# Down weights of five expert pairs loaded as 128 whole lines per chunk instead of 256 half lines

### What is the reference?

```
def hierarchical_moe(h, ..., w_gate, w_up, w_down):      # 16 experts, D = 1024, FF = 512
    ...                                                   # routing: comb_dense (tokens x 16)
    for e in range(N_EXPERTS):
        a = jax.nn.silu(hf @ w_gate[e]) * (hf @ w_up[e])
        y = y + comb_dense[:, e:e + 1] * (a @ w_down[e])
```

### What was edited?

For pairs 2 to 6 (`WHOLE`) the four down units become units ("rows", p, kt), kt = 0 to 3: 128 lines of each of the pair's two experts, all 1024 columns, so that a partition takes one run of 4 KB. All four are loaded together, behind the gu units of expert 2p+2 and ahead of those of expert 2p+3. `down_rows` makes the products in the order of before (column half, then the four blocks of 128 lines, then the two experts), so each of the four units is read in both halves, and is given free in the second. A new semaphore, `rows_spent`, counts them (five steps a pair: one at the end of the first half, for ACT, and one per unit in the second). `used_up` tells SP which semaphore frees a unit. To have a semaphore left, several small ones of the early stages are merged (`consts_set`, `early_T`, `small_exp`, `gains_in`) and one without a waiter goes. The path for overflowing experts keeps its old units.

```diff
+WHOLE = range(2, PAIRS - 1)
...
-        if n >= lag:
+        if n >= lag and (n - lag) // 2 not in WHOLE:
             out += [("down", n - lag, j) for j in range(2)]
+        elif n >= lag and n % 2 == 0:
+            out += [("rows", (n - lag) // 2, kt) for kt in range(4)]
...
+SINGLE = [u for u in UNITS if u[0] != "rows"]
+FAST = len(SINGLE)
+ROWS_OF_PAIR = 5
...
+        def used_up(u):
+            kind, n, j = UNITS[u]
+            if kind == "rows":
+                return rows_spent, ROWS_OF_PAIR * WHOLE.index(n) + 1 + j + 1
+            return spent, SINGLE.index((kind, n, j)) + 1
...
-                if what == "down":
+                if what == "rows":
+                    src = a["w_exp_down"][0, 2 * n + c % 2][P * j:P * j + P, :]
+                elif what == "down":
...
-                    sp.wait_ge(spent, chunks[at - RAWX] // 2 + 1)
+                    sp.wait_ge(*used_up(chunks[at - RAWX] // 2))
...
-            def y_hi(p, src, weights, units):
+            def y_hi(p, src, weights, done, units):
                 act.wait_ge(s_("combs_ready"), weights)
-                act.wait_ge(spent, units)
+                act.wait_ge(done, units)
...
+            def down_rows(dst, p, half):
+                for kt in range(4):
+                    slot, times = fill_of("rows", p, kt)
+                    pe.wait_ge(*landed(slot, times))
+                    for i in range(2):
+                        mm = pe.matmul(dst[row_half[i], :], aT[:, kt, row_half[i]], HOMES[2 * slot + i][0][:, 512 * half:512 * half + 512],
+                                       start=(kt == 0), stop=(kt == 3), skip_group_check=True)
+                    if half or kt == 3:
+                        mm.then_inc(rows_spent, 1)
...
-                    for j in range(2):
-                        down(bank[1], j, fill_of("down", n - 2, j))
+                    if p in WHOLE:
+                        down_rows(bank[1], p, n % 2)
+                    else:
+                        for j in range(2):
+                            down(bank[1], j, fill_of("down", n - 2, j))
```

More of the change, by code:

```diff
@@ L487, in _ @@
                 else:
-                    sp.wait_ge(spent, chunks[at - RAWX] // 2 + 1)
+                    sp.wait_ge(*used_up(chunks[at - RAWX] // 2))
                 load_chunk(slot, c, UNITS)
-            sp.wait_ge(spent, chunks[max(at for at in range(len(chunks)) if at % RAWX == FIN_SLOT)] // 2 + 1)
-            sp.dma_start(g_fin, a["g_final"].partition_broadcast(P)).then_inc(s_("gfinal_in"), 16)
+            sp.wait_ge(*used_up(chunks[max(at for at in range(len(chunks)) if at % RAWX == FIN_SLOT)] // 2))
+            sp.dma_start(g_fin, a["g_final"].partition_broadcast(P)).then_inc(s_("gains_in"), 16)
             sp.wait_ge(s_("overflow_ready"), 1)
@@ L494, in _ @@
             with sp.If(over > 0):
-                sp.wait_ge(spent, PASS)
+                sp.wait_ge(spent, FAST)
                 with sp.Fori(0, ROUNDS) as r:
                     for c in range(2 * PASS):
-                        sp.wait_ge(spent, r * PASS + PASS + c // 2 - RAWG // 2 + 1)
+                        sp.wait_ge(spent, r * PASS + FAST + c // 2 - RAWG // 2 + 1)
                         load_chunk(c % RAWG, c, SPILL_UNITS)
@@ L664, in _ @@
                     act.wait_ge(s_("rows_in"), 16 * (len(ROWS) + 3))
[L665 removed]
+                    act.activation(da[:, 0:8], a_log, ACT.Exp).then_inc(s_("small_exp"), 1)
                     act.wait_ge(s_("lam_dots"), 2)
[L667 removed]
+                    act.activation(lam[:, 2:4], lam[:, 0:2], ACT.Exp).then_inc(s_("small_exp"), 1)
                 if name == "q":
@@ L681, in _ @@
                     act.wait_ge(s_("dt_arg"), 1)
-                    act.activation(sp_e, sp_z, ACT.Exp, scale=-1.0).then_inc(s_("dt_exp"), 1)
+                    act.activation(sp_e, sp_z, ACT.Exp, scale=-1.0).then_inc(s_("small_exp"), 1)
                 if n == FIRST["bcd"] + 1:
-                    act.wait_ge(s_("consts_set"), 1)
+                    act.wait_ge(s_("consts_set"), 2)
                     act.activation(flip_r[:, :], flip[:, :], ACT.Copy).then_inc(s_("toep_ready"), 1)
@@ L689, in _ @@
                 if n == LAST["bcd"] + 1:
-                    act.wait_ge(s_("early_T"), 2)
+                    act.wait_ge(s_("early_T"), 3)
                     act.activation(xr[:, 4:6, TAPS - 1:], pT[:, :].rearrange("p (k n) -> p k n", k=2), ACT.Copy)\
@@ L862, in y_last_hi @@
                     if j:
-                        act.wait_ge(spent, PASS)
+                        act.wait_ge(spent, FAST)
                     else:
@@ L876, in _ @@
                 if n < EXPERTS:
-                    silu(gate_bank(n), n, UNIT["gu", n, 3] + 1)
+                    silu(gate_bank(n), n, SINGLE.index(("gu", n, 3)) + 1)
                 if e >= 2 and g + 1 < GROUPS:
@@ L883, in _ @@
                     sel_cols(n // 2, n // 2 + 1)
-                if 2 <= n <= EXPERTS:
-                    y_hi(p, bank[1], p + 1, UNIT["down", n - 2, 1] + 1)
+                if p in WHOLE:
+                    y_hi(p, bank[1], p + 1, rows_spent, ROWS_OF_PAIR * WHOLE.index(p) + (ROWS_OF_PAIR if n % 2 else 1))
+                elif 2 <= n <= EXPERTS:
+                    y_hi(p, bank[1], p + 1, spent, SINGLE.index(("down", n - 2, 1)) + 1)
                 if n == EXPERTS + 1:
@@ L898, in _ @@
                             for half in range(2):
-                                y_hi(p, bank[1], r * PAIRS + PAIRS + p + 1, r * PASS + PASS + 12 * p + 8 + 2 * half + 2)
+                                y_hi(p, bank[1], r * PAIRS + PAIRS + p + 1, spent, r * PASS + FAST + 12 * p + 8 + 2 * half + 2)
                 act.wait_ge(s_("scatter_pe"), T * EXPERTS * (ROUNDS + 1))
@@ L943, in _ @@
                 if t == 0:
-                    dve.wait_ge(s_("g_cols_pe"), 1)
+                    dve.wait_ge(s_("early_T"), 1)
                     dve.tensor_copy(g_cols[:, :], bank[0][:, 0:KD]).then_inc(s_("g_cols_ready"), 1)
@@ L992, in softplus_begin @@
             def softplus_begin():
-                dve.wait_ge(s_("dt_exp"), 1)
+                dve.wait_ge(s_("small_exp"), 3)
                 link(dve.tensor_scalar(sp_q, sp_e, 2.0, None, ALU.add))
@@ L1075, in _ @@
                 if n == LAST["k"] + 1:
-                    dve.wait_ge(s_("early_T"), 1)
+                    dve.wait_ge(s_("early_T"), 2)
                     dve.tensor_copy(vecT[:, :], pO[:, 0:50]).then_inc(s_("vecT_ready"), 1)
                 if n == 5:
-                    dve.wait_ge(s_("consts_set"), 1)
+                    dve.wait_ge(s_("consts_set"), 2)
                     link(dve.tensor_copy(iota, ints[:, 0:P]))
@@ L1461, in gained @@
                 dve.tensor_tensor(hm[:, t, c], bank[4 + 2 * t + half][:, :], g_fin[:, c], ALU.mult).then_inc(s_("gained_rows"), 1)
-            dve.wait_ge(s_("gfinal_in"), 16)
+            dve.wait_ge(s_("gains_in"), 32)
             gained(0, 0)
@@ L1487, in keep_warm @@
                     pe.matmul(dst[:, 0:P], ident[:, :], ident[:, :], start=True, stop=True)
-            pe.wait_ge(s_("ident_set"), 1)
+            pe.wait_ge(s_("consts_set"), 1)
             keep_warm(WARM[0], bank[0])
-            pe.wait_ge(s_("gmix_in"), 16)
-            pe.transpose(bank[0][:, 0:KD], g_rows[:, :], ident[0:KD, 0:KD]).then_inc(s_("g_cols_pe"), 1)
+            pe.wait_ge(s_("gains_in"), 16)
+            pe.transpose(bank[0][:, 0:KD], g_rows[:, :], ident[0:KD, 0:KD]).then_inc(s_("early_T"), 1)
             def to_cols(name, src, ready, count_, kts, banks, per, steps=None):
@@ L1691, in _ @@
                         for at, (u, w_) in enumerate(((0, 0), (0, 1), (1, 1))):
-                            mm = pe.matmul(dst[:, P * at:P * at + P], xc[64 * g:64 * g + 64, 4, P * u:P * u + P],
-                                           xc[64 * g:64 * g + 64, 5, P * w_:P * w_ + P], start=True, stop=True)
-                    mm.then_inc(s_("bc_pe"), 1)
+                            pe.matmul(dst[:, P * at:P * at + P], xc[64 * g:64 * g + 64, 4, P * u:P * u + P],
+                                      xc[64 * g:64 * g + 64, 5, P * w_:P * w_ + P], start=True, stop=True)
                 if s == 7:
```

13 lines of the change are left out of this document (7 added, 6 removed).

### What does the profiler show before the change?

One profiled execution on the slowest core, in us unless ns is written; L12 is line 12 of the kernel. 1 busy time (PEld: TensorE's weight loads), 2 busy tenths in 40 slices (PEclk: granted clock), 3 DMA queues, 4 the chain that ended last, 5 costly groups with the idle time before them and its releaser, 6 DMA issues.

```text
span 504.1 us, 7151 instructions
## 1 busy us (share of the span) xinstructions
PE 489.8 (97%) x2784; PEld 333.7 (66%) x2784; DVE 249.4 (49%) x469; ACT 196.6 (39%) x353; POOL 15.7 (3%) x30
## 2 busy tenths in 40 slices
PE   8999999999999999999999999999999999999993
PEld 8998998788888888878998534433443344433331
DVE  3764787988788689976664621111111111111113
ACT  5464667557626555345674211111211121111113
POOL 2000000000120000000100000000000000000000
PEclk9999999999999999999999999999999999999998
DMA  7797675543456448986799799999999999999992
GB/s 254 240 324 212 206 236 182 167 151 114 129 172 202 155 132 226 381 309 210 280 406 402 279 409 403 399 400 400 403 404 400 399 400 405 403 401 399 399 364 89
DMA packets 68026, 149.28 MB, mean 296 GB/s; under 512 B 8790, under 2 KB 15124, under 8 KB 67988
## 3 DMA queue, kind: packets, MB, share of 16 engines
q1 hardware_dynamic: 67684, 148.24, 81.0%
q10 hardware_dynamic: 304, 0.53, 0.3%
HBM read 147.69 MB, written 1.05 MB: 295 GB/s over the span
## 4 chain that ended last, share of the span: by engine, by line
PE 51%; issue 45%; DVE 2%; ACT 1%; POOL 0%; POOLq 0%; DVEq 0%; ACTq 0%
PE bank L1480 14%; PE bank L1481 14%; PE bank L1482 14%; PE bank L1487 2%; PE bank L1503 1%; PE bank L1591 1%; PE bank L1614 1%; PE bank L1587 1%; DVE al L957 1%; PE bank L1753 0%; PE bank L1736 0%; ACT ah L593 0%; PE bank L1776 0%; PE bank L1705 0%; PE bank L1745 0%
## 5 line engine op out<-in xcount | busy, mean ns | idle before, releaser
L971 DVE TENSOR_TENSOR wl<-raw,wh 128x1024 fp32r<-128x1024 f32 (+1 forms) x80 | 94.2, 1197 | 31.8 <-ACT wh L593 30.2
L593 ACT ACTIVATE wh<-raw 128x1024 fp32r<-128x1024 f32 (+1 forms) x80 | 81.5, 1041 | 55.7 <-PE bank L1482 40.3
L1480 PE MATMUL bank<-wh,ah 128*128 128x512 f32 (+2 forms) x248 | 95.1, 384 | 0.8 <-issue 0.8
L1481 PE MATMUL bank<-wl,ah 128*128 128x512 f32 (+2 forms) x248 | 93.3, 376 | 0.0
L1482 PE MATMUL bank<-wh,al 128*128 128x512 f32 (+2 forms) x248 | 93.3, 376 | 0.0
L1480 PEld LDWEIGHTS bank<-wh,ah 128*128 128x128 f32 x248 | 46.7, 188 | 9.3 <-issue 1.3
L1482 PEld LDWEIGHTS bank<-wh,al 128*128 128x128 f32 x248 | 46.6, 188 | 8.6
L1481 PEld LDWEIGHTS bank<-wl,ah 128*128 128x128 f32 x248 | 46.7, 188 | 7.8
L1480 PE MATMUL bank<-ah,wh 128*128 128x256 f32 x160 | 45.6, 285 | 0.6 <-DVE wl L971 0.4
L1481 PE MATMUL bank<-al,wh 128*128 128x256 f32 x160 | 45.3, 283 | 0.0
L1482 PE MATMUL bank<-ah,wl 128*128 128x256 f32 x160 | 45.3, 283 | 0.0
(11 more groups left out here) (372 smaller groups left out, 910.1 us busy)
## 6 DMA issues: line engine op xcount, KB each, us to landing
raw<-in_w_in SPq DMA_DIRECT2D x48, 512.0 KB, 5.0
wh_raw<-in_w_exp_up SPq DMA_DIRECT2D x13, 512.0 KB, 12.3
raw<-in_w_branch SPq DMA_DIRECT2D x12, 512.0 KB, 4.2
wl_raw<-in_w_exp_gate SPq DMA_DIRECT2D x12, 512.0 KB, 11.3
gates<-in_w_exp_gate SPq DMA_DIRECT2D x11, 512.0 KB, 11.1
raw<-in_w_exp_up SPq DMA_DIRECT2D x11, 512.0 KB, 12.5
gates<-in_w_exp_down SPq DMA_DIRECT2D x10, 512.0 KB, 10.6
gates<-in_w_exp_up SPq DMA_DIRECT2D x9, 512.0 KB, 11.1
```

The lines of the kernel that those rows point to most:

```text
L593: act.activation(dst, src, ACT.Copy, scale=scale).then_inc(done, 1)
L971: dve.tensor_tensor(wl[:, n % RING, 0:sz], raw[:, n % RING, 0:sz], wh[:, n % RING, 0:sz].bitcast(F32), ALU.subtract)\
L1480: pe.matmul(dst, st[0], mv[0], start=start, stop=False, skip_group_check=True)
L1481: pe.matmul(dst, st[0], mv[1], start=False, stop=False, skip_group_check=True)
```

### What were the times without the change?

| | |
|---|---|
| runs | 506.12, 506.44, 509.62 us, median 506.44 |
| profiled execution, first to last instruction | 504.1 us |
| PE busy | 489.8 us (97%) |
| DMA in the expert stage | 400 GB/s, 16 engines busy |
| read from HBM | 147.69 MB |

### Did it help?

The kernel needs nearly the same time, 0.5% more.

| | before | changed |
|---|---|---|
| median of 20 runs, us | 506.56 | 509.39 |
| profiled span, us | 504.1 | 507.9 |

The ratio of changed to before is 1.005, with a 95% interval of 1.0039 to 1.0061: 2.0 to 3.1 us slower. The forecast was +1.8 us (508.2) in a range of 506.3 to 511.6, "no change by 1%, on the slow side". Mechanism and place were right, the loss was somewhat larger than the sum.

A forecast was written before the change was run, and what follows sets the result against it. PE was taken to bound the kernel, the DMA just keeping up. Expert 15 +1.8, unit 94 -0.1 and the queue at unit 55 +0.1 sum to +1.8 us, forecast 508.2 us, range 506.3 to 511.6.

The forecast's parts named there:

- What bounds the kernel: Expert stage: PE bounds it, never waiting for a weight until unit 94; the DMA only just keeps up.
- PE's own work: On PE in the changed pairs: same products, 20 added waits, at most 0.4 us in all, taken as nil.
- The DMA's rate: Weight stream: 4 KB runs save 0.13 us for each of 20 units, 2.6 us earlier at unit 91's place.
- The order of loading: Pair 6: expert 15's gate-up units load two places later, so PE stops in expert 15 for 1.8 us.
- Slots held longer: Unit 55 waits for pair 2's first rows unit, freed only in the second half; charged 0.1 us.
- rival 3: Unit 55: held slots starve the queue, SP standing from 368 to 379.4; +10.4 us, 516.8, chance 0.07.
- the prediction's list of signs: Expected in the changed profile: expert 15 waits of 1 to 2 us, SP pause of about 9 us before unit 55.
- Theory C: From the experiments' expectations: slots held until the second half starve the queue, and this loses the time.
- The 0.1 us at unit 94: Near the end of the stream: PE's small wait for the DMA at unit 94 goes, a gain of 0.1 us.
- g_final: End of the load stream: waits for pair 6's second rows unit, lands by about 491, used at 495.6; cost 0.
- Rival 1: Expert 15: longer runs give nothing, PE loses 4.4 us plus 0.1 at the queue; 510.9, chance 0.15.
- Rival 2 and 4: 2: longer runs give more or reserve is larger, 506.4 to 507.3, chance 0.14. 4: faster by over 1%, chance 0.02.

The follow-up runs named there:

- Pairs 2 to 5: The change for pairs 2 to 5 only, pair 6 loaded as before; against the kernel before, ratio 0.9993.
- pairs 3 to 5: The change for pairs 3 to 5 only, pairs 2 and 6 loaded as before; against the kernel before, ratio 0.9991.
- short pair 5: Changed kernel with only 64 of 1024 columns of pair 5's down weights loaded, all products kept; against the kernel before, ratio 0.9992.
- pairs 3 to 6: The change for pairs 3 to 6 only, pair 2 loaded as before; against the kernel before, ratio 1.0034.
- new order, old runs: Changed kernel's load order and slot releases, but down units loaded as before in two 2 KB runs per partition; 511.87 us, ratio 1.0105 against the kernel before.
- pair 2 alone: The change for pair 2 only, all other pairs loaded as before; against the kernel before, ratio 0.9991.
- merged semaphores alone: No pair has the new units; only the merged semaphores and split bookkeeping remain; against the kernel before, ratio 0.9997.
- short pair 3: Changed kernel with only 64 of 1024 columns of pair 3's down weights loaded, 3.75 MB less; against the kernel before, ratio 1.0050.

### Why was the prediction right, and where its sizes were off?

- *What bounds the kernel: PE, the DMA just keeping up.* Right. Pairs 2 to 5 and pairs 3 to 5 make the DMA faster and leave the time; short pair 5 gives it 9 us and leaves the time too.
- *PE's own work: nothing.* Right: stretches equal to 0.01 us with 0, 4, 12, 16 and 20 of the added waits.
- *The DMA's rate: 0.13 us a unit.* Right. Pairs 3 to 5 gave 1.6 us for 12 units, pairs 3 to 6 gave 2.1 for 16 (143.9 against 146.0); in pairs 3 to 6 all 37 units behind unit 54 took 2.56 us. The Trainium skill's 512 bytes for the full line rate ("DMA: Bandwidth & Descriptors", section "Specifications") would have made the new order with old runs as fast as the changed kernel; it is 2.5 us slower (511.87 against 509.39). The measurement decides: at 2 KB the full rate is not reached here. The fixed overhead per packet in the Trainium skill (the same page, section "Why small descriptors are slow (HBM only)"), from which the prediction worked out 2.3% as an estimate, has the right sign and about half the size of the 4 to 6% in the traces.
- *The order of loading: 1.8 us at expert 15, alone there.* Right in place and kind: four waits, at the gate-up products of expert 15, and none elsewhere. The size was 3.0 in the profile, all four units late instead of three. Of the 1.2 us between, 1.0 is that unit 91 landed at 478.4 in the clock of before instead of 477.4, which is the next point, and 0.14 that a product starts this long after its unit has landed (478.75 to 478.89), which the sum took as 0.
- *Slots held longer: 0.1 us.* **This is the term that was mis-sized.** It measured 1.4 us: 37 units behind unit 54 took 96.1 us instead of 94.6 in pairs 3 to 6, without the pause; pair 2 alone shows 1.4 as well. Of this 0.3 fell at unit 55 itself, 0.9 at units 64 and 65 and 0.2 at unit 74. It is also why the landings were not 2.6 us earlier at unit 91 but 1.4 (144.65 us from unit 35 on, against 146.01). Expert 15's 1.8 and this 1.4 make 3.2; the measured stretch is +3.04. The latency was read right (4.0 us against 4.1, issue at 379.7 against 379.4); SP stood for 11.3 us, as rival 3 has it (368 to 379.4), not the 9 of the prediction's list of signs. The queue as a whole did not run dry, but the stream thinned out: 345 GB/s from 380 to 383 us and 370 from 383 to 386, where pairs 3 to 6 moved 410 and 406 and new order, old runs 408 in both. I had compared only the first chunk with the stream and left no room for what an almost empty queue does to 16 engines. Theory C names this mechanism, and it is part of the loss, but only together with the order at expert 15: pair 2 alone has the pause and no loss in time.
- *The 0.1 us at unit 94, g_final, merged semaphores*: no wait of PE for a DMA is left at the last units, and merged semaphores alone cost nothing.
- Rival 1 (longer runs give nothing) fell with the new order, old runs. Rival 3 (starved queue) was right on the place and far too high in price; yet short pair 3 shows its mechanism at work, 9 us of gain swallowed by the held slot. Rival 2 and 4 did not happen.
- The profiled span grew by 3.8 us, the runs by 2.0 to 3.1. Of the 3.8, 3.0 is expert 15, 0.3 came ahead of the experts, and 0.6 lies between the first scaled rows (498.31 and 501.56) and the end, while the last units gave 0.1 back. The 0.3 and the 0.6 can't be told from the spread between profiles: the expert stage begins between 283.5 and 286.4 us in the profiles of the experiments, and the end takes 5.8 us before, 6.4 in the changed kernel, 6.5 with merged semaphores alone and 7.1 in short pair 5, two kernels whose runs are as fast as before.

The odd step at unit 64 needs a closer look. The DMA view from 407 to 409 us of the changed kernel shows one instruction packet beside the weights:

```profile
q1 hardware_dynamic: 220, 0.81, 101.8%
q8 instruction: 1, 0.02, 3.5%
```

It takes 3.5% of 16 engines for 2 us, which is one engine for 1.1 us, just the size of the step. Such packets come every 20 to 28 us in every kernel, though, and in the kernel before seven of the eight between 314 and 481 us leave no step. Steps of about 1 us a few microseconds behind one of them came at units 64 (changed, short pair 5), 56 (pair 2 alone, short pair 3) and 73 (pairs 2 to 5). These are the kernels with the pause before unit 55, all but one (new order, old runs). The six others have their step at unit 92 or 93, behind the packet at 480 to 484 us (3.6 to 4.1 us for the unit instead of 2.7; in the kernel before it is the eighth packet, at 480.9). So most kernels have one full step of this kind, and with the pause it mostly comes ahead of expert 15 instead of behind it.

Why it can do that shows in the 16 steps by which a landing chunk raises its semaphore, whose times the trace keeps; I read them as one for each DMA engine. In the changed kernel the last of the 16 came 0.20 us behind the last but one at unit 63 and 1.10 us behind it at unit 64, with the other 15 as close together as before: one engine was late by the length of the packet. Ahead of the pause, at unit 54, 12 of the 16 came at least 1.1 us before the last, and one of these can lose 1.1 us without moving the landing. Behind it, at unit 63, only 4 did (2 in short pair 5), against 11 at the same unit in the kernel before and in new order, old runs, where the pause ended with more work in the queue. This fits the thinner stream from 380 to 386 us: the engines that lead run out of work and wait for the last. What stays argued is that the packet sat on the late engine: the trace does not name engines, and no run moved the packet.

### What carries over to other kernels?

When two resources are both full, ask for the reserve of the one that leads, unit by unit, at the place where it is smallest: a change of load order was free at experts 7 to 13, where the kernel before had 8 to 26 us in hand, and was paid in full at expert 15, where it had 1.0. A buffer that is held longer is an anchor for a queue that issues in order: whatever the transfers have gained ahead of it is lost at the moment when SP must wait, so saved bytes only count behind the last such wait (9 us saved ahead of it gave nothing, as many behind it gave the whole loss back). And a faster transfer is worth nothing to an engine that does not wait for it; here it only paid back a part of what the new order took.

### What did the runs show of the hardware?

- Chunks of 512 KB with one run of 4 KB per partition stream at 2.56 us per MB, with two runs of 2 KB at 2.65 to 2.71. With 20 units in the second form in place of the first the runs were 2.5 us longer (511.87 against 509.39).
- A chunk issued with some 3 us of work left in the queue landed 4.0 us later, against 15 us in a full queue. Even though the queue was never empty by this count, the stream lost 0.3 us at once and 1.1 us later. With 4.3 us left (new order, old runs) it lost nothing before unit 91.
- The 16 steps of one landing chunk lie up to 1.8 us apart in a full stream and 1.3 us behind the pause (units 54 and 63 of the changed kernel). A delay of 1.1 us on one engine can move the landing only when that engine has less than this to spare; 12 of 16 had that much ahead of the pause, 4 behind it.
- PE's stretch over 16 experts repeats to 0.01 us between kernels when no DMA wait falls in it, so such a stretch shows losses far below what the runs can tell.
